# A streaming encoder layer on eight cores: norm sums on GpSimd, a merged softmax denominator, one convolution tap on VectorE, deferred scratch stores and twelve weight slots in buffers that are free early

## The chip, the cores and the metric

The kernel runs on the eight cores of one Trainium2 chip. Each core computes one stream of 8192 frames and two short sample streams of 16 frames; the cores do not talk to each other. The metric is device time in microseconds (us) of the slowest core. The kernel before took 3982.32 us in the median of three runs (3974.52 to 4207.09); the three were 3974.52, 3982.32 and 4207.09 us.

## The reference

One layer is computed, with 1024 model features, eight heads of 128, two key-value heads and 2816 features in the feed-forward part:

```python
h = rms_norm(x, norm_mix_g)                       # mean of squares over 1024 features
u, q, k, v, gl = split(h @ w_in)
u = causal_dwconv(u, width 4)                     # four taps per feature
r = sigmoid(u @ w_a + b_a); i = sigmoid(u @ w_x + b_x)      # block-diagonal, 128 x 128 blocks
a = exp(-8 * r * softplus(-lam))
b = sqrt(1 - a*a) * (i * u);  h_t = a_t * h_{t-1} + b_t     # scan over frames
q = rms_norm(q, q_norm_g); k = rms_norm(k, k_norm_g)        # per head
s = q.k * scale - slope * |distance|              # window: this 64-frame chunk and two before it
p = exp(s); o = (p @ v) / (sum(p) + exp(sink))
mixed = sigmoid(gA) * (y_rnn @ w_rnn_proj) + sigmoid(gB) * (o @ w_attn_proj)
x = x + mixed @ w_out
h2 = rms_norm(x, norm_ffn_g)
a, b = split(h2 @ w_up)
x = x + (gelu(causal_dwconv(a, width 3)) * b) @ w_down
```

Outputs are the new `x` of all streams and the carried states.

## The kernel before

Features lie on the 128 partitions, frames on the free axis. A core's 8192 frames are 16 tiles of 512 frames (tile 0 to tile 15); the 32 sample frames ride along with tile 0 as a second, narrow stream. Every projection is cut into blocks of 128 output features: `mm8` (L635 to L644) multiplies one weight block of up to eight 128x128 squares with the 512 frames, eight matmuls into one PSUM bank. A tile has 118 such blocks of eight and eight of six.

**Stages of a tile.** The front (`front`, L1061) does the first norm (`n1`, L782), the units U (recurrent branch, `u_unit`), K and Q (`qk_unit`), V and A (attention, `att_unit`). The back does `mid` (gates and branch projections), `outp` (output projection and the second norm), `up` (feed-forward with its convolution) and `down`. The front of tile t+1 is run among the back of tile t. Tile 0's own front has nothing to run beside it.

**Order of the work.** Each operation is recorded with a duration from a small table (`t_act`, `t_dve`, `t_pe`), a due value `P.v` and the buffers that it needs. A list scheduler (`schedule`, L155) then lays all operations out in its own model of time, picks buffers from pools, and fixes the order of each engine's queue and the semaphore waits. On the chip every engine goes through its queue strictly in that order. Caps limit how many PSUM banks (`PS`) or `LT` buffers each class of work (front F, back B, short-lived G) may hold.

**Weights.** They lie in DRAM as float32. In tile 0 a weight block is loaded through the POOL queue, which casts to bfloat16 (L626), into a ring of 11 slots, and is then stored by the SP queue as bfloat16 into a scratch in DRAM (L631). In the tiles after that SP loads it from the scratch (L633). Loads into the ring keep one common order over both queues. The activations `x` are double-buffered by tile in `xt`; tile 1's `x` goes into `xt[:, 1]`. `hTa` and `hTb` hold the normed activations for the front and for `up`.

**What the change touches.** The norm sums (`norm_part`, L696): ScalarE squares a 128-feature block of `x` (L699), and TensorE adds its 128 partitions up by a matmul with a matrix of ones (L701); eight such matmuls make one norm. The softmax denominator (`att_unit`, L927): one matmul with ones for each of the two key blocks, L932 being the product with v. The convolution (`conv`, L720): ScalarE writes the first tap with the bias (L723), the columns that reach back into the tile before get an addition (L726, on POOL after tile 0), VectorE adds the other taps (L730).

## Time and profile before

| | us |
|---|---|
| median of three runs | 3982.32 |
| profiled execution, its own time | 3986.18 |
| its span, slowest core (core 4) | 3984.6 |
| spans of the eight cores | 3971.7 to 3984.6 |
| TensorE busy (core 4) | 3846.6 |
| ScalarE / VectorE / GpSimd busy | 2827.6 / 2496.1 / 212.2 |

The profile gives the busy time of each engine, a timeline of instructions, the waits with what ended them, and the DMA queues. PE is TensorE, ACT ScalarE, DVE VectorE, POOL GpSimd, SP the queue that issues most transfers. A matmul's listed length includes its way through the array, so the pace of a chain is read from start to start. The granted clock of TensorE is given as a share of full speed.

### The profile page before, as it was taken

The page shows a single profiled execution, that of the slowest core. Times are in us where ns is not written, and L with a number is a line of the kernel's source. Part 1 is how long each engine was busy: PE and PEld are TensorE (multiplying, and loading weights), DVE is VectorE, ACT ScalarE, POOL GpSimd, SP SyncE. Part 2 cuts the span into 40 slices and gives each one's busy share as a digit, 9 for nine tenths or more (in the row PEclk, how much of TensorE's full clock was granted, in tenths as well). Part 3 has the DMA queues.
Part 4 walks back from the last instruction along what each step waited for, and adds up shares of the span by engine and source line. Part 5 has one row for each costly group of instructions (what it writes and reads, how often), then busy time and mean ns, then how long its engine had stood idle before and what let it go on. Part 6 is the DMA issues. An engine that isn't in the chain of part 4 may idle for free.

```text
span 3984.6 us, 65039 instructions; the slowest of 8 cores (3971.7 to 3984.6 us)
## 1 busy us (share of the span) xinstructions
PE 3846.6 (97%) x18520; PEld 1780.6 (45%) x18892; DVE 2496.1 (63%) x4576; ACT 2827.6 (71%) x4650; POOL 212.2 (5%) x752
## 2 busy tenths in 40 slices
PE   5788999999999999999999999999999999999989
PEld 2344444444444444444444444444444444444434
DVE  5656476574756757576575756757475675757634
ACT  6767577686867768586786867768586776858642
POOL 2111100000000000000000000000000000000000
PEclk8899999999999999999999999999999999999999
DMA  8599845546454554545546455554646555565544
GB/s 181 98 192 196 224 138 154 162 139 184 136 180 140 146 172 137 182 138 171 147 137 186 134 180 139 155 161 139 184 136 181 139 141 179 135 181 140 154 133 141
DMA packets 325196, 626.70 MB, mean 157 GB/s; under 512 B 36784, under 2 KB 55376, under 8 KB 320720
## 3 DMA queue, kind: packets, MB, share of 16 engines
q1 hardware_dynamic: 305984, 588.68, 50.3%
q0 software_dynamic: 18864, 33.82, 6.0%
q8 instruction: 164, 2.69, 0.3%
q14 instruction: 184, 1.51, 0.1%
HBM read 589.54 MB, written 67.09 MB: 165 GB/s over the span
## 4 chain that ended last, share of the span: by engine, by line
PE 91%; DMA 3%; issue 2%; DVE 2%; ACT 1%; SPq 0%; DVEq 0%; ACTq 0%; POOLq 0%; POOL 0%
PE ps L643 83%; PE ps L883 1%; PE ps L701 1%; PE ps L927 1%; PE ps L932 1%; PE ps L913 1%; PE ps L804 1%; DMA ring<-wb 1%; PE ps L849 1%; DMA ring<-wsc 1%; DMA xt<-xp 0%; DVE tt L730 0%; DMA wsc<-ring 0%; DMA yp<-xt 0%; DVE hTb L713 0%
## 5 line engine op out<-in xcount | busy, mean ns | idle before, releaser
L643 PE MATMUL ps<-hTb,ring 128*128 128x512 bf16 x5550 | 1270.1, 380 | 17.5 <-DVE hTb L713 8.2
L643 PE MATMUL ps<-hTa,ring 128*128 128x512 bf16 x4240 | 1006.8, 383 | 35.0 <-DMA ring<-wsc 20.1
L643 PEld LDWEIGHTS ps<-hTb,ring 128*128 128x128 bf16 x5632 | 549.5, 98 | 673.2 <-issue 20.4
L643 PEld LDWEIGHTS ps<-hTa,ring 128*128 128x128 bf16 x4352 | 426.5, 99 | 546.8 <-issue 52.6
L643 PE MATMUL ps<-actb,ring 128*128 128x512 bf16 x2750 | 625.3, 379 | 3.7 <-issue 0.2
L730 DVE SCALAR_TENSOR_TENSOR tt<-ps,prm_s,tt 128x511 f32<-128x511 f32 x704 | 522.9, 745 | 47.8 <-POOL tt L726 23.8
L643 PEld LDWEIGHTS ps<-actb,ring 128*128 128x128 bf16 x2816 | 275.6, 98 | 332.4 <-issue 1.6
L965 ACT ACTIVATE tt<-ps,dv 128x512 f32<-128x512 f32 x256 | 174.0, 680 | 290.2 <-PE ps L643 289.4
L723 ACT ACTIVATE tt<-ps,prm_s 128x512 f32<-128x512 f32 x352 | 271.0, 771 | 121.2 <-PE ps L643 107.8
L1034 DVE TENSOR_TENSOR actb<-ps,tt 128x512 bf16<-128x512 f32 x352 | 239.9, 685 | 169.6 <-PE ps L643 165.7
L806 ACT ACTIVATE fset<-ps,dv 128x512 f32<-128x512 f32 x248 | 157.2, 684 | 195.1 <-PE ps L804 194.6
L730 DVE SCALAR_TENSOR_TENSOR fset<-ps,prm_s,fset 128x511 f32<-128x511 f32 x372 | 276.8, 744 | 29.0 <-POOL fset L726 16.9
L977 DVE TENSOR_TENSOR mq<-ps,tt 128x512 bf16<-128x512 f32 x128 | 87.1, 690 | 280.2 <-ACT tt L969 206.9
L1050 DVE TENSOR_TENSOR xt<-ps,xt 128x512 f32<-128x512 f32 x128 | 88.3, 690 | 247.2 <-PE ps L643 247.2
L643 PE MATMUL ps<-yr,ring 128*128 128x512 bf16 x1006 | 233.9, 380 | 1.0
L643 PE MATMUL ps<-mq,ring 128*128 128x512 bf16 x993 | 229.1, 380 | 3.2 <-DVE mq L987 1.6
L643 PE MATMUL ps<-ya,ring 128*128 128x512 bf16 x992 | 230.4, 379 | 1.8
L1030 ACT ACTIVATE tt<-tt 128x512 f32<-128x512 f32 x352 | 210.1, 623 | 21.2 <-DVE tt L730 18.2
L699 ACT ACTIVATE sq<-xt 128x512 bf16<-128x512 f32 x256 | 154.5, 623 | 69.3 <-DVE xt L999 23.4
L984 DVE TENSOR_TENSOR mb<-ps,tt 128x512 bf16<-128x512 f32 x128 | 88.3, 690 | 149.2 <-ACT tt L969 57.8
L1030 ACT ACT_TABLE_LOAD x139 | 178.3, 1283 | 3.1 <-DVE tt L730 0.6
L916 DVE TENSOR_TENSOR lt<-ps,btab 128x512 f32<-128x512 f32 x254 | 168.1, 683 | 16.8 <-PE ps L913 16.3
(184 smaller groups left out, 4471.5 us busy)
## 6 DMA issues: line engine op xcount, KB each, us to landing
ring<-wsc SPq DMA_DIRECT2D x1770, 256.0 KB, 2.7
xt<-xp SPq DMA_DIRECT2D x64, 512.0 KB, 6.1
yp<-xt SPq DMA_DIRECT2D x32, 1024.0 KB, 5.3
ring<-wb POOLq DMA_DIRECT2D x118, 256.0 KB, 7.3
wsc<-ring SPq DMA_DIRECT2D x118, 256.0 KB, 6.9
ring<-wsc SPq DMA_DIRECT2D x120, 192.0 KB, 2.5
ring<-w POOLq DMA_DIRECT2D x8, 192.0 KB, 7.2
wsc<-ring SPq DMA_DIRECT2D x8, 192.0 KB, 6.7
```

The lines of the kernel that those rows point to most:

```text
L643: fns.append(lambda e, kc=kc: e.matmul(pbuf.t[:, 0:W], lhsT=wbuf.t[:, kc * 128:(kc + 1) * 128], rhs=rhs(k0 + kc), start=start and kc == 0, ...
L699: P.add("act", lambda e: e.activation(out=sqb.t[:, 0:W], in_=s.x(m), func=AF.Square), reads=[s.xk(m)], writes=[sqb], dur=t_act(W))
L723: P.add("act", lambda e: e.activation(out=acc()[:, 0:W], in_=ps.t[:, 0:W], func=AF.Identity, bias=bcol, scale=wcol(ntap - 1)), reads=[ps] ...
L730: P.add("dve", lambda e, k=k: e.scalar_tensor_tensor(out=segv(acc()[:, 0:W], s)[:, :, k:L], in0=segv(ps.t[:, 0:W], s)[:, :, 0:L - k], scal ...
L806: P.add("act", lambda e, pg=pg, col=col, dvc=dvc: e.activation(out=fs.t[0][:, col, 0:W], in_=pg.t[:, 0:W], func=AF.Exp, scale=-1.0, bias=d ...
L916: P.add("dve", lambda e, sp_=sp_, sb=sb, nk=nk, kb=kb: e.tensor_tensor(out=sb.t[0:nk, 0:N].rearrange("p (h q) -> p h q", h=4), in0=sp_.t[0 ...
L965: P.add("act", lambda e, g=g, ps=ps, half=half, m=m, W=W: e.activation(out=g.t[:, 0:W], in_=ps.t[:, 0:W], func=AF.Exp, bias=dv[:, DV_NBG + ...
L977: P.add("dve", lambda e, g=g, ps=ps, s=s, m=m, W=W: e.tensor_tensor(out=s.mq(m), in0=ps.t[:, 0:W], in1=g.t[:, 0:W], op=ALU.mult), reads=[g ...
L984: P.add("dve", lambda e, g=g, ps=ps, mb=mb, W=W: e.tensor_tensor(out=mb.t[:, 0:W], in0=ps.t[:, 0:W], in1=g.t[:, 0:W], op=ALU.mult), reads= ...
L1030: P.add("act", lambda e, g=g, W=W: e.activation(out=g.t[:, 0:W], in_=g.t[:, 0:W], func=AF.Gelu), reads=[g], writes=[g], dur=t_act(W), tset ...
L1034: P.add("dve", lambda e, g=g, ps=ps, s=s, i=i, W=W: e.tensor_tensor(out=s.ac(i), in0=ps.t[:, 0:W], in1=g.t[:, 0:W], op=ALU.mult), reads=[g ...
L1050: P.add("dve", lambda e, s=s, ps=ps, m=m: e.tensor_tensor(out=s.x(m), in0=ps.t[:, 0:s.W], in1=s.x(m), op=ALU.add), reads=[ps, s.xk(m)], wr ...
```

## The change

Six things are done:

- **First norm** (tiles 1 to 15): the squares of the eight blocks are added up by POOL into an `lt` buffer (seven additions of 128x512), and one matmul with ones closes the norm in the place of eight.
- **Second norm** (every tile, and the sample stream): the first six blocks are added by POOL (five additions), then three matmuls follow in the place of eight.
- **Denominator:** where a prompt attention unit has two key blocks, VectorE adds the two probability tiles (bfloat16, 128x512) and one matmul with ones follows in the place of two.
- **First tap of the width-4 convolution** in tile 0 and for the sample stream: on VectorE in the place of ScalarE.
- **Weights of tile 0:** the first twelve of `mid` go into twelve slots that lie in `xt[:, 1]` (eight) and `hTb` (four), outside the common ring order, with a wait until unit U1 of tile 0 is done. Tile 1's `x` can be loaded only when the eight are used up.
- **Scratch stores:** of the blocks from `w_out` on, the fourth of every five is stored in tile 1 and the fifth in tile 2 and not in tile 0. That is 28 stores; 28 blocks are loaded as float32 by POOL again in tile 1, and 14 in tile 2.

The planner's table gets a duration for POOL additions (0.15 us and 0.0018 us per column), TensorE's is 512/2370 us in the place of 512/2400 + 0.003, and the caps of PSUM banks F and G and of `LT` F rise by one.

```diff
@@ -511,12 +515,18 @@
-    PS = Pool("ps", [b[:, :] for b in banks], caps={"B": 4, "F": 3, "G": 3})
+    PS = Pool("ps", [b[:, :] for b in banks], caps={"B": 4, "F": 4, "G": 4})
...
+    xrt = xt[:, 1, :, :].rearrange("p a b -> p (a b)").bitcast(BF16).rearrange("p (a b) -> p a b", a=8)
+    hrt = hTb[:, :, :].rearrange("p a b -> p (a b)").rearrange("p (a b) -> p a b", a=4)
+    RINGX = Pool("ringx", [xrt[:, i, :] for i in range(8)] + [hrt[:, i, :] for i in range(4)],
+                 dsems={q: [P.dsem(f"{q}ringx{i}") for i in range(12)] for q in ("pool",)},
+                 keys=[("x", 1, m) for m in range(8)] + [("hbp", m) for m in range(8)])
...
@@ -615,20 +625,24 @@
     def weight(ti, blk, third=False):
-        buf = Buf(RING)
+        early = ti == 0 and P.cls == "B" and xuse[0] < 12
+        xuse[0] += early
+        buf = Buf(RINGX if early else RING)
...
-        if ti == 0:
-            P.dma(lambda e: e.dma_start(out=buf.t[:, 0:n], in_=src[blk, :, :]), None, reads=XG, writes=[buf], queue="pool", nbytes=128 * n * 4,
-                  ringload=True)
...
+        when = 0 if (blk < 50 and not third) else (0, 0, 0, 1, 2)[blk % 5]
+        if ti <= when:
+            P.dma(lambda e: e.dma_start(out=buf.t[:, 0:n], in_=src[blk, :, :]), None, reads=XG + ([("yrp", 1)] if early else []),
+                  writes=[buf], queue="pool", nbytes=128 * n * 4, ringload=not early)
+            if ti == when:
...
@@ -689,16 +703,30 @@
     def norm_part(s, m):
...
+        last = s.nsum - 1
+        if m == 0 and last > 0:
+            P.add("act", lambda e: e.activation(out=acc.t[:, 0:W], in_=s.x(0), func=AF.Square), reads=[s.xk(0)], writes=[acc],
+                  dur=t_act(W))
+            return
...
+        if m < last:
+            P.add("pool", lambda e: e.tensor_tensor(out=acc.t[:, 0:W], in0=acc.t[:, 0:W], in1=sqb.t[:, 0:W], op=ALU.add),
+                  reads=[sqb, acc], writes=[acc], dur=t_pool(W))
+            return
+        if m == last and last > 0:
+            P.add("pool", lambda e: e.tensor_tensor(out=sqb.t[:, 0:W], in0=acc.t[:, 0:W], in1=sqb.t[:, 0:W], op=ALU.add),
+                  reads=[sqb, acc], writes=[sqb], dur=t_pool(W))
+        P.add("pe", lambda e: e.matmul(nps.t[:, 0:W], lhsT=onesb[:, :], rhs=sqb.t[:, 0:W], start=(m == last), stop=(m == 7)),
...
@@ -720,8 +748,12 @@
+        if s.t == 0 and ntap == 4:
+            P.add("dve", lambda e: e.tensor_scalar(out=acc()[:, 0:W], in0=ps.t[:, 0:W], scalar1=wcol(ntap - 1), scalar2=bcol,
+                                                   op0=ALU.mult, op1=ALU.add), reads=[ps] + DVK, writes=[acckey], dur=t_dve(W))
...
@@ -780,7 +812,7 @@
-        norm_begin(s)
+        norm_begin(s, 8 if s.t > 0 else 1)
@@ -922,11 +954,18 @@
+        if s.id == "p" and len(pts) == 2:
+            pd = Buf(MB)
+            P.add("dve", lambda e: e.tensor_tensor(out=pd.t[:, 0:N], in0=pts[0][0].t[:, 0:N], in1=pts[1][0].t[:, 0:N], op=ALU.add),
+                  reads=[pts[0][0], pts[1][0]], writes=[pd], dur=t_dve2(N) + 0.1)
+            dsrc = [(pd, 128)]
...
@@ -990,7 +1029,7 @@
-            norm_begin(s)
+            norm_begin(s, 6)
```

Three places show what the scheduler makes of it.

TensorE's queue in a middle tile, where the first norm of the next tile stands among `mid` (ps<-yr are branch projections, ps<-hTa gates, ps<-sq,onesb the norm); before:

```order
L643 MATMUL ps<-yr,ring 128x512 x8
L701 MATMUL ps<-sq,onesb 128x512 x3
L643 MATMUL ps<-yr,ring 128x512 x8
L701 MATMUL ps<-sq,onesb 128x512 x2
L643 MATMUL ps<-hTa,ring 128x512 x8
L701 MATMUL ps<-sq,onesb 128x512 x3
L643 MATMUL ps<-hTa,ring 128x512 x8
```

and now:

```order
L657 MATMUL ps<-hTa,ring 128x512 x16
L657 MATMUL ps<-yr,ring 128x512 x8
L729 MATMUL ps<-sq,onesb 128x512
L657 MATMUL ps<-yr,ring 128x512 x8
L657 MATMUL ps<-hTa,ring 128x512 x16
```

Seven matmuls are gone; the one that is left stands where the first three stood, and waits for the last POOL addition.

The POOL queue in tile 0, from the copies that close the front's first part to the next halo work (L1116, L1118 and L1155, L1157 are those copies; ring<-wb are weight loads); before:

```order
L778 TENSOR_TENSOR hcf<-hcf,hct 128x22
L626 DMA ring<-wb 128x1024 x2
L1118 COPY vb<-vb 128x256
L626 DMA ring<-wb 128x1024 x15
L753 TENSOR_TENSOR hcu<-st,prm_s 128x24
```

and now:

```order
L810 TENSOR_TENSOR hcf<-hcf,hct 128x22
L639 DMA ring<-wb 128x1024 x5
L1157 COPY vb<-vb 128x256
L639 DMA xt<-wb 128x1024 x8
L639 DMA hTb<-wb 128x1024 x4
L639 DMA ring<-wb 128x1024 x8
L785 TENSOR_TENSOR hcu<-st,prm_s 128x24
```

The twelve loads into `xt` and `hTb` come right behind the 18 loads of the front, and the ring goes on behind them.

The SP queue in tile 0 (wsc<-ring are scratch stores, ring<-wsc loads for tile 1's front, xt<-xp the load of tile 1's `x`); before:

```order
L631 DMA wsc<-ring 128x1024 x4
L871 DMA ksn<-tt_s 128x32
L631 DMA wsc<-ring 128x1024 x8
L555 DMA xt<-xp 128x1024 x4
L871 DMA ksn<-tt_s 128x32
```

and now:

```order
L645 DMA wsc<-xt 128x1024 x7
L645 DMA wsc<-hTb 128x1024 x4
L645 DMA wsc<-ring 128x1024 x6
L647 DMA ring<-wsc 128x1024
L645 DMA wsc<-ring 128x1024 x4
L565 DMA xt<-xp 128x1024 x4
L645 DMA wsc<-ring 128x1024
```

The load of tile 1's `x` has moved from behind 12 scratch stores to behind 40 of them, into `mid`, and with it tile 1's first norm.

## Rows read from the trace of the kernel before

**Rows 1.** Page, part 1: busy us, share of the span, instructions.

```profile
PE 3846.6 (97%) x18520; PEld 1780.6 (45%) x18892; DVE 2496.1 (63%) x4576; ACT 2827.6 (71%) x4650; POOL 212.2 (5%) x752
```

**Rows 2.** Stretches: length, busy us of each engine, granted clock, DMA share, GB/s.

```profile
20.00:160.00 140.00, 84.13 (x456) 37.25 (x466) 90.45 (x254) 106.35 (x277) 18.83 (x43) 0.78 0.63 132
160.00:460.00 300.00, 266.16 (x1899) 130.91 (x1935) 174.75 (x433) 199.76 (x386) 55.85 (x114) 0.95 0.92 197
460.00:3984.00 3524.00, 3491.07 (x16153) 1610.81 (x16477) 2218.75 (x3864) 2512.41 (x3965) 127.04 (x575) 1.00 0.53 155
```

**Rows 3.** All waits of PE from 470 us on: total us, times, longest.

```profile
PE ps L643 <- DVE hTb L713: 7.2, 1, 7.2
PE ps L643 <- DVE mq L987: 1.6, 1, 1.6
PE ps L701 <- ACT sq L699: 1.5, 1, 1.5
```

**Rows 4.** Groups by line: norm and denominator matmuls (busy, mean ns, idle before).

```profile
L701 PE MATMUL ps<-sq,onesb 128*128 128x512 bf16 x255 | 80.7, 390 | 14.0 <-ACT sq L699 13.9
...
L927 PE MATMUL ps<-pT,onesb 128*128 128x512 bf16 x252 | 75.8, 382 | 6.9 <-ACT pT L919 6.6 <-ACT fset L806 0.2
```

**Rows 5.** PE timeline in a middle tile: start us, length us.

```profile
2124.16 3.62 PE L643 MATMUL ps<-yr,ring 128*128 128x512 bf16 x16
2127.61 3.62 PE L643 MATMUL ps<-hTa,ring 128*128 128x512 bf16 x15
```

**Rows 6.** Longest wait of PE from 160 to 470 us.

```profile
PE ps L643 <- DMA ring<-wsc: 20.1, 5, 10.3
```

**Rows 7.** PE timeline: the chain behind the longest of these waits.

```profile
314.91 3.57 PE L643 MATMUL ps<-hTa,ring 128*128 128x512 bf16 x8 [10.27 <-DMA ring<-wsc]
```

**Rows 8.** DMA, 160 to 460 us: packets, MB, share of 16 engines; us to landing.

```profile
q0 software_dynamic: 13824, 24.65, 57.8%
q1 hardware_dynamic: 18049, 34.00, 33.2%
...
ring<-wb POOLq DMA_DIRECT2D x88, 256.0 KB, 7.3
```

**Rows 9.** DMA, 60 to 160 us.

```profile
q0 software_dynamic: 2000, 3.63, 25.6%
q1 hardware_dynamic: 3311, 6.60, 18.8%
```

**Rows 10.** Waits of the SP queue, 160 to 480 us.

```profile
SPq L357 <- DMA ring<-wb: 189.3, 77, 16.5
...
SPq L357 <- DMA kso<-ck: 8.2, 1, 8.2
```

**Rows 11.** ScalarE groups, 20 to 160 us.

```profile
L723 ACT ACTIVATE actb<-ps,prm_s 128x32 f32<-128x32 f32 (+1 forms) x12 | 5.9, 496 | 0.0
...
L699 ACT ACTIVATE sq<-xt 128x512 bf16<-128x512 f32 x8 | 5.0, 624 | 1.4 <-DMA xt<-xp 1.4
...
L723 ACT ACTIVATE fset<-ps,prm_s 128x512 f32<-128x512 f32 x4 | 3.1, 763 | 0.0
```

**Rows 12.** VectorE groups, whole span.

```profile
L999 DVE TENSOR_TENSOR xt<-ps,xt 128x512 f32<-128x512 f32 x128 | 88.3, 690 | 98.4 <-PE ps L643 97.4 <-PE ps L701 1.0
...
L827 DVE TENSOR_TENSOR fset<-fset 128x512 f32<-128x512 f32 x124 | 85.0, 685 | 28.2 <-ACT fset L825 27.9
...
L987 DVE TENSOR_TENSOR mq<-mq,mb 128x512 bf16<-128x512 bf16 x128 | 54.4, 425 | 12.2 <-DVE mb L984 1.4
```

**Rows 13.** POOL groups, whole span.

```profile
L726 POOL TENSOR_TENSOR tt<-tt,hcf 128x2 f32<-128x2 f32 x330 | 68.0, 206 | 1281.2 <-ACT tt L723 1281.2
...
L1118 POOL COPY vb<-vb 128x256 bf16<-128x256 bf16 x15 | 9.4, 627 | 83.9 <-PE ps L932 73.0 <-ACT vb L886 10.9
...
L774 POOL TENSOR_TENSOR hcf<-st,prm_s 128x44 f32<-128x44 f32 x17 | 4.6, 271 | 4.6 <-DVE st L734 4.5 <-POOL hct L776 0.2
```

**Rows 14.** POOL timeline: the 18th weight load of tile 0.

```profile
57.09 0.53 POOL L626 DMA_DIRECT2D ring<-wb  x1 [2.41 <-PE ps L804]
```

More of the change, by code:

```diff
@@ L722, in conv @@
         nh = ntap - 1
-        P.add("act", lambda e: e.activation(out=acc()[:, 0:W], in_=ps.t[:, 0:W], func=AF.Identity, bias=bcol, scale=wcol(ntap - 1)),
-              reads=[ps] + DVK, writes=[acckey], dur=t_act(W, 2))
+        if s.t == 0 and ntap == 4:
+            P.add("dve", lambda e: e.tensor_scalar(out=acc()[:, 0:W], in0=ps.t[:, 0:W], scalar1=wcol(ntap - 1), scalar2=bcol,
+                                                   op0=ALU.mult, op1=ALU.add), reads=[ps] + DVK, writes=[acckey], dur=t_dve(W))
+        else:
+            P.add("act", lambda e: e.activation(out=acc()[:, 0:W], in_=ps.t[:, 0:W], func=AF.Identity, bias=bcol,
+                                                scale=wcol(ntap - 1)), reads=[ps] + DVK, writes=[acckey], dur=t_act(W, 2))
         if s.id == "s" or s.t > 0:
@@ L924, in att_unit @@
         lt = sbf(LT, s)
+        if s.id == "p" and len(pts) == 2:
[3 more added lines that the diff above has]
+            dsrc = [(pd, 128)]
+        else:
+            dsrc = [(pt, nk) for (pt, vv, vk, nk) in pts]
         fns = []
-        for i, (pt, vv, vk, nk) in enumerate(pts):
+        for i, (pt, nk) in enumerate(dsrc):
             fns.append(lambda e, pt=pt, nk=nk, i=i: e.matmul(den.t[:, 0:N], lhsT=onesb[0:nk, :], rhs=pt.t[0:nk, 0:N],
-                                                             start=(i == 0), stop=(i == len(pts) - 1)))
-        P.add("pe", fns, reads=[p[0] for p in pts] + ["onesb"], writes=[den, lt], dur=len(fns) * t_pe(N))
+                                                             start=(i == 0), stop=(i == len(dsrc) - 1)))
+        P.add("pe", fns, reads=[p[0] for p in dsrc] + ["onesb"], writes=[den, lt], dur=len(fns) * t_pe(N))
         fns = []
```

22 lines of the change are left out of this document (13 added, 9 removed).

## The prediction

> **What bounds the kernel now.** I read the page first. PE is busy 97% of the span and ACT 71% [rows 1], so a saving counts in full only where PE would otherwise wait for nothing. Then the stretches [rows 2]: they fall into three stages. Up to 160 us, tile 0's front runs alone: PE is busy 84 of 140 us, at a mean granted clock of 0.78, and ACT 106. From 160 to 460 us, tile 0's back with tile 1's front: PE is busy 266 of 300, and the DMA engines 92%. From 460 us on, fifteen tiles: PE is busy 3491 of 3524 us at the full clock, DMA 53%. The list of waits says how hard the third stage is bound: in 3500 us PE waits three times, 10.3 us together [rows 3]. There the time is the number of columns that PE streams; in the first two it is something else, and each has to be priced by itself.
>
> **Matmuls taken away.** The first norm loses 7 matmuls of 512 columns per tile, the second 5, the denominators 8. In tiles 1 to 15 that is 20 x 15 = 300. (All in all 311; the groups they come from are [rows 4].) The price is not the listed mean of 0.38 to 0.39 us, which includes the way through the array; in a chain 16 of them start in 2127.61 - 2124.16 = 3.45 us, 0.2157 us each [rows 5]. 300 x 0.2157 = **64.7 us**. They lie on the path, since PE has nothing to wait for there. Tile 0 loses 11 more, 2.4 us, worth this only if PE is the bound there too. What replaces them lies beside: per tile 12 additions on POOL, which is nearly idle in this stage (127 of 3524 us [rows 2]), and 8 additions on VectorE at 0.425 us [rows 12], 3.4 us in a tile of about 235 in which VectorE works 148 (2219/15). If that cover went, the same additions would come back through a late sum, which is a rival below.
>
> **The POOL addition** is not in the trace at 512 columns. From below: two-input POOL operations take 0.206 us at 2 columns and 0.271 at 44 [rows 13], 1.55 ns per column, so 0.99 us at 512. From above: the copy of 256 columns takes 0.627 us [rows 13]; twice that is 1.25. I take 1.1, near the first, the same kind of operation; the planner books 1.07, so the order on PE is laid out about right. The Trainium skill, GPSIMD Engine Reference, section 3.1, measures about 2.6 cycles per element for a two-input addition and advises VectorE for such work; at 1.2 GHz that gives an estimate of 1.11 us and a dispatch, and the sum would be about 2 us less by it. No row here is as wide.
>
> **Tile 0's front.** ACT works 106 of 140 us [rows 2], 76%, and the rest are chains that pass through it. Taken off it: the first taps, 5.9 + 3.1 = 9.0 us, and the 5.0 us of squares of tile 1's first norm [rows 11], which now comes in `mid`, since its `x` is loaded later. Added: one early gate, three operations that I bound by 0.76 each, 2.3 us. Net 11.7 us less. VectorE gets 8 taps of 0.69 [rows 12], 5.5 us and some narrow ones, and loses tile 1's norm, about as much; it is at 65% here. Of the 11.7 I count ACT's share, 76%: **8.9 us**. From below nothing, if the chain through ACT and VectorE is as long as before (the tap costs 0.69 there and not 0.76); from above 20, if the raised caps let two units overlap more.
>
> **Tile 0's back.** PE idles 33.8 of 300 us; 20.1 of it waits for loads of tile 1's weights from the scratch, in five waits [rows 6]. After each the clock is at half: 8 matmuls are listed at 3.57 us [rows 7], as many as 16 take at the full clock (3.62 [rows 5]), 1.7 us lost, four times, 6.7 us. Why the loads are late: a weight load takes 0.578 x 300 / 96 = 1.81 us of all 16 engines, a store 0.332 x 300 / 34.0 x 0.262 = 0.77 us [rows 8], together 2.6 us, while PE uses a block in 1.73 us and the sample's eight narrow matmuls. The DMA work of the stage is 91% of 300, 273 us, against 266 us of PE work. The change takes out of this stage 12 loads and 12 stores (31 us: the 12 slots are filled right after the front's 18th load, which is issued at 57 us [rows 14], in a stretch where DMA is busy 44% [rows 9]) and 28 stores (22 us), and puts in tile 1's `x`, 2.1 MB, 6 us. 273 - 47 = 226 us of DMA work against some 260 of PE: PE becomes the bound. Of 20.1 + 6.7 I count three quarters, **20 us**. The remainder stays because SP still waits 8.2 us for one copy of the sample cache in the midst of it, and for weights to land [rows 10]. Ends: 0 and 26.8. The early gate may stand on PE before its weight has landed; the first load behind the 18th has some 20 us for that, so nothing.
>
> **What is paid back.** In tiles 1 and 2, 42 blocks come as float32 again and 28 stores follow: 42 x (1.81 - 0.77) + 28 x 0.77 = 65 us of DMA work in 470 us that have 47% free; hidden, but POOL and SP each wait in order, so 2 us (0 to 10). Sums late by 0.03 us times four: 2 us with the rounding to whole chains.
>
> **Sum.** 64.7 + 2.4 + 8.9 + 20 - 4 = 92 us. The profiled execution took 3986.2 us (its span 3984.6 and 1.6 around it), so 3894; it lies 3.9 above the median of the runs shown, so the forecast is **3890 us**, 2.3% less.
>
> **Rivals.**
> A (0.68): as above, 3865 to 3912.
> B (0.19): tile 0's back stays as long, because its waits come from SP's order and not from the amount of DMA work. For it: SP spends 189 us waiting for weights to land, and the 8.2 us behind one copy stand right ahead of the 10.27 us stall [rows 7, 10]. Against it: loads of weights land after 7.3 us there [rows 8], with the engines full. Then 64.7 + 2.4 + 5 remain: 3986 - 72 - 4 = about 3912.
> C (0.05), slower than before: the sum on POOL is the new wait. PE's one norm matmul stands where the first three stood, and the four additions behind the last four squares must be over. ScalarE makes those squares in 0.62 us each [rows 11], so POOL sets the pace: PE is late by 4 x (a - 1.07) per tile, a being the time of one addition. It eats the whole 92 us at 6.1 us per tile, a = 2.6 us; at 3 us the kernel takes 4006. Both ends of my bound speak against that.
> D (0.05): VectorE and POOL get in each other's way. As a mechanism here: each of those four additions waits for one VectorE operation with two SBUF inputs, 0.685 us [rows 12]; 2.7 us per tile, 41 in all, 3931. The Trainium skill, SBUF — State Buffer, section "Who interferes with whom", has the rule: a VectorE instruction with two SBUF inputs and a GpSimd instruction that reads SBUF cannot run together, and the second blocks for the first's whole length. In the stretch of the first norm most VectorE work has one input in PSUM, as the first row of [rows 12] has, so few additions would meet one; no row here shows one that did.
> E (0.03): tiles 1 and 2 stall behind POOL's weight loads, 42 times 1 us: 3932.
>
> **How the numbers follow.** 2% of the time before is 80 us, about what a measurement of this kernel can tell from no change; 3903 is the border. A lies below it in all but a twentieth, B in a seventh, C to E above: faster 0.68, within 2% 0.30, slower 0.02. The range takes A whole, B, and the ends of front and back: 3862 (20 and 26.8 us, nothing paid back: 114 us, and a little for the pace) to 3930.
>
> **What would show it.** Right: in the third stage PE's matmuls are fewer by 20 per tile and its waits stay near 10 us; 512-column POOL additions of 1.0 to 1.25 us; the wait of PE for ring<-wsc in tile 0 falls from 20 to under 7 us, and DMA there to about 85%; the front ends some 9 us earlier. Wrong: PE waits at the norm matmul for POOL (C, D); tile 0's stalls stand where they stood (B); or new waits for ring<-wb in tiles 1 and 2 (E).

## The result, and the profile after

The changed kernel took 3927.3 us (median of 4 runs, 3925.4 to 3929.5). Against the kernel before it is 0.9872 of its time, 95% interval 0.9848 to 0.9895: about 51 us less, 1.3%, where 92 us were forecast. The profiled execution fell from 3986.2 to 3928.2 us, 58.0 less, its span from 3984.6 to 3926.6. (Now and then a die runs at a lower granted clock for part of a run; such runs, the 4207.09 us before among them, are left out of every ratio and median here, so the time before in the ratio is 3978.4 us, midway between 3974.52 and 3982.32.)

The page of the changed kernel, part 1, columns as in [rows 1]:

```profile
PE 3799.2 (97%) x18576; PEld 1746.4 (44%) x18576; DVE 2589.6 (66%) x4718; ACT 2809.7 (72%) x4638; POOL 462.7 (12%) x984
```

The stretches, columns as in [rows 2], cut at the same points of the program: tile 0's front, its back, the rest.

```profile
20.00:144.20 124.20, 77.48 (x438) 34.34 (x439) 89.75 (x256) 88.53 (x242) 23.81 (x52) 0.77 0.86 176
144.20:438.80 294.60, 266.97 (x1957) 131.22 (x1956) 190.53 (x462) 211.23 (x407) 71.19 (x124) 0.97 0.81 165
438.80:3920.00 3481.20, 3449.15 (x16172) 1579.22 (x16168) 2296.00 (x3975) 2500.82 (x3966) 356.73 (x787) 1.00 0.55 159
```

In the long stretch PE is busy for all but 32 us. The list of its waits there, from 438.8 us on (total us, times, longest), answers to [rows 3] and shows what is new. (In the changed file L657 are the chains, L643 before; L720 the squares, L729 the norm's matmuls, L741 its scaling; L723 and L727 POOL's additions; L1004 and on the gates.)

```profile
PE ps L657 <- DVE hTb L741: 18.1, 15, 7.2
PE ps L657 <- DVE ya L982: 3.5, 13, 0.3
PE ps L729 <- DVE mq L1016: 2.4, 1, 2.4
PE ps L729 <- POOL sq L727: 2.3, 1, 2.3
PE ps L966 <- DVE mb L959: 2.3, 2, 1.2
PE ps L657 <- DVE mq L1026: 1.6, 1, 1.6
PE ps L729 <- ACT sq L720: 1.1, 1, 1.1
PE ps L657 <- DVE st L868: 0.5, 1, 0.5
```

From 10.3 us in three waits they have become 31.8 in 35. The longest, 7.2 us for hTb, was there before (it is in the last tile); the others under hTb are 14 of 0.78 us on the mean.

Four marks on PE's timeline cut the run so that every kernel can be compared: F, the first matmul of tile 0's mixer projection (the end of the front); U1 and U3, the first matmul on hTb in tiles 1 and 3; and P, the period of a steady tile between two such matmuls (the shortest that recurs). The gain by these cuts, in us of the profiled runs:

| stretch | before | after | gain | forecast |
|---|---|---|---|---|
| to F | 159.0 | 144.2 | 14.8 | 8.9 |
| F to U1 | 392.4 | 387.1 | 5.3 | 20 + 2.4 + 4.3 (one tile's 20 matmuls) = 26.7 |
| U1 to U3, two tiles | 474.1 | 474.0 | 0.1 | 8.6 - 4 = 4.6 |
| U3 to the last matmul | 2953.1 | 2915.1 | 38.0 | 12 x 4.31 = 51.8 |
| P | 237.02 | 234.07 | 2.95 | 4.31 |

The front gave more than forecast, all the rest less. The most is missing in tile 0's back (21 us) and in the steady tiles (14).

### The profile page after: what moved, and what is told of

It reads as the page before. It is cut to its first block, busy times and chain, and to the rows that moved or that the text cites. A ratio compares the mean times of both kernels' runs of the same rounds, so it can differ in the third digit from the quotient of the medians.

```text
span 3926.6 us, 65567 instructions; the slowest of 8 cores (3904.2 to 3926.6 us)
## 1 busy us (share of the span) xinstructions
PE 3799.2 (97%) x18576; PEld 1746.4 (44%) x18576; DVE 2589.6 (66%) x4718; ACT 2809.7 (72%) x4638; POOL 462.7 (12%) x984
## 4 chain that ended last, share of the span: by engine, by line
PE 86%; DVE 5%; DMA 3%; ACT 3%; issue 2%; POOL 0%; SPq 0%; DVEq 0%; ACTq 0%; POOLq 0%
PE ps L657 80%; DVE hTb L741 2%; PE ps L915 1%; DMA xt<-xp 1%; PE ps L971 1%; PE ps L836 1%; PE ps L945 1%; DMA yp<-xt 1%; PE ps L966 1%; PE ps L881 1%; DVE fset L762 1%; DMA ring<-wsc 1%; ACT L978 0%; DMA ring<-wb 0%; PE ps L729 0%
## 5 line engine op out<-in xcount | busy, mean ns | idle before, releaser
L657 PE MATMUL ps<-hTb,ring 128*128 128x512 bf16 x5632 | 1268.3, 379 | 27.5 <-DVE hTb L741 18.1
L657 PE MATMUL ps<-hTa,ring 128*128 128x512 bf16 x4304 | 998.1, 383 | 22.2 <-DMA ring<-wsc 9.0
L657 PEld LDWEIGHTS ps<-hTb,ring 128*128 128x128 bf16 x5632 | 546.7, 98 | 693.2 <-issue 44.1
L657 PEld LDWEIGHTS ps<-hTa,ring 128*128 128x128 bf16 x4304 | 420.9, 98 | 529.2 <-issue 39.1
L657 PE MATMUL ps<-actb,ring 128*128 128x512 bf16 x2816 | 632.5, 380 | 0.1
L657 PEld LDWEIGHTS ps<-actb,ring 128*128 128x128 bf16 x2816 | 275.7, 98 | 332.6 <-issue 3.3
L1004 ACT ACTIVATE tt<-ps,dv 128x512 f32<-128x512 f32 x256 | 173.7, 678 | 270.3 <-PE ps L657 270.3
L723 POOL TENSOR_TENSOR lt<-lt,sq 128x512 f32<-128x512 f32 x154 | 179.7, 1167 | 620.6 <-ACT sq L720 612.6
L657 PE MATMUL ps<-ya,ring 128*128 128x512 bf16 x1024 | 234.4, 379 | 0.0
L657 PE MATMUL ps<-mq,ring 128*128 128x512 bf16 x1024 | 227.0, 379 | 1.6 <-DVE mq L1026 1.6
L657 PE MATMUL ps<-yr,ring 128*128 128x512 bf16 x976 | 223.0, 379 | 0.0
L758 POOL TENSOR_TENSOR tt<-tt,hcf 128x2 f32<-128x2 f32 x330 | 75.7, 229 | 1185.3 <-ACT tt L755 1184.9
L951 ACT ACTIVATE pT<-lt 128x512 bf16<-128x512 f32 x254 | 155.9, 623 | 48.8 <-DVE lt L948 46.5
```

Of the source, the lines that this page charges most:

```text
L657: fns.append(lambda e, kc=kc: e.matmul(pbuf.t[:, 0:W], lhsT=wbuf.t[:, kc * 128:(kc + 1) * 128], rhs=rhs(k0 + kc), start=start and kc == 0, ...
L723: P.add("pool", lambda e: e.tensor_tensor(out=acc.t[:, 0:W], in0=acc.t[:, 0:W], in1=sqb.t[:, 0:W], op=ALU.add), reads=[sqb, acc], writes=[ ...
L951: P.add("act", lambda e, sb=sb, pt=pt, nk=nk: e.activation(out=pt.t[0:nk, 0:N], in_=sb.t[0:nk, 0:N], func=AF.Exp), reads=[sb], writes=[pt] ...
L1004: P.add("act", lambda e, g=g, ps=ps, half=half, m=m, W=W: e.activation(out=g.t[:, 0:W], in_=ps.t[:, 0:W], func=AF.Exp, bias=dv[:, DV_NBG + ...
```

## The experiments

All marks at one place; what each run showed is told below it. Ratios are to the kernel before, run on the same chip.

| run | ratio (95%) | F | U1 | U1 to U3 | P |
|---|---|---|---|---|---|
| before | 1 | 159.0 | 551.4 | 474.1 | 237.02 |
| changed | 0.9872 (0.9848 to 0.9895) | 144.2 | 531.3 | 474.0 | 234.07 |
| e1 narrow sums | 0.9873 (0.9857 to 0.9888) | 144.2 | 530.3 | 475.6 | 234.07 |
| e2 norm 2 on PE | 0.9869 (0.9848 to 0.9891) | 143.0 | 526.8 | 472.1 | 234.21 |
| e3 no early slots | 0.9856 (0.9839 to 0.9874) | 143.8 | 528.3 | 473.2 | 234.07 |
| e4 four early slots | 0.9883 (0.9866 to 0.9899) | 142.6 | 534.8 | 470.3 | 234.07 |
| e5 no early, three squares | 0.9817 (0.9778 to 0.9856) | 144.7 | 525.6 | 478.2 | 233.35 |
| e6 two denominator matmuls | 0.9887 (0.9850 to 0.9925) | 142.7 | 520.7 | 474.7 | 235.4 to 236.5 |
| e7 norm 1 on PE | 0.9907 (0.9871 to 0.9943) | 143.2 | 526.4 | 478.2 | 235.58 |
| e8 no deferred stores | 0.9885 (0.9832 to 0.9938) | 143.7 | 532.4 | 468.1 | 234.07 |
| e9 denominators from tile 2 | 0.9858 (0.9835 to 0.9882) | 143.8 | 528.5 | 476.6 | 234.07 |
| e10 tap on ScalarE | 0.9877 (0.9860 to 0.9894) | 143.4 | 529.2 | 478.7 | 234.08 |
| e11 caps as before | 0.9884 (0.9868 to 0.9899) | 140.5 | 521.1 | 477.7 | 235.09 |
| e12 four parts undone | 0.9847 (0.9827 to 0.9868) | 141.9 | 537.8 | 466.8 | 233.35 |
| f1 tap and caps as before | 0.9936 (0.9920 to 0.9953) | 157.4 | 538.5 | 481.7 | 235.09 |
| f2 tap, caps, costs alone | 0.9974 (0.9964 to 0.9984) | 146.6 | 537.8 | 474.1 | 237.02 |
| f3 down projection not deferred | 0.9846 (0.9815 to 0.9876) | 146.1 | 524.5 | 467.5 | 233.36 |
| f4 the same, den from tile 2 | 0.9833 (0.9817 to 0.9850) | 145.1 | 524.7 | 468.7 | 233.35 |
| g1 tile 0's sums on PE | 0.9901 (0.9867 to 0.9935) | 143.7 | 545.1 | 469.1 | 233.36 |
| g2 tile 0's sums on VectorE | 0.9847 (0.9825 to 0.9870) | 143.4 | 537.7 | 469.5 | 233.36 |

The ratios of most runs overlap. P is the same to 0.02 us in ten tiles in a row of the changed kernel, so differences in it are read from the profile. In some profiles other tiles are longer than P, in e1 by up to 2.0 us and in e6 by up to 1.1; P says nothing of these. F and U1 come from one profile each, and every edit also gives the planner another order. How much that alone does is not known; e9 to e11 show U1 8 us apart for edits that don't touch tile 0's weights, and g1 and g2, further below, 13 and 20 us. So a difference in U1 of that size shows no cause by itself.

### The steady tiles: the second norm (e1, e2)

e1 keeps every instruction's place and makes the sum of the second norm short:

```
-        W = s.W
+        W, NW = s.W, (s.W if s.nsum == 8 else 8)
...   in both additions:
-  out=acc.t[:, 0:W], in0=acc.t[:, 0:W], in1=sqb.t[:, 0:W]
+  out=acc.t[:, 0:NW], in0=acc.t[:, 0:NW], in1=sqb.t[:, 0:NW]
```

(The addition that closes the sum writes `sqb` and is cut in the same way.)

> As the changed kernel, but the five GpSimd additions of the second norm work on 8 of 512 columns; the sum of the other columns is left out. The order on every engine is the same. Theory 1 (the sum is late: additions of 1.17 us that also meet VectorE operations with two SBUF inputs): PE's wait for hTb in the third stage, 18.1 us in the changed kernel, falls to under 4 us, and the whole is 14 to 20 us shorter, 3907 to 3913 us. Theory 2 (the place of the norm's matmuls in PE's order and the squares set the wait): the wait stays at 15 us or more, and the time within 4 us of 3927.

The wait for hTb from 700 us on is 17.4 us (changed kernel 17.5) and the time 3927.9 us, as theory 2 has it. The first theory, the forecast's rivals C and D carried over from the first norm to the second, falls: neither the 1.16 us of an addition nor its meeting with VectorE sets the wait. Where the wait is, is on PE's timeline. Changed kernel, a middle tile (start us, length us, engine, line, operation):

```profile
2161.24 1.91 PE L915 MATMUL ps<-wvs,hTa 128*128 128x256 bf16 x16
2162.99 1.89 PE L657 MATMUL ps<-hTa,ring 128*128 128x512 bf16 x8
2164.71 0.60 PE L729 MATMUL ps<-sq,onesb 128*128 128x512 bf16 x2
2165.14 1.91 PE L915 MATMUL ps<-wvs,hTa 128*128 128x256 bf16 x16
2166.89 0.38 PE L729 MATMUL ps<-sq,onesb 128*128 128x512 bf16 x1
...
2175.60 6.63 PE L657 MATMUL ps<-hTb,ring 128*128 128x512 bf16 x30 [0.78 <-DVE hTb L741]
```

and ScalarE's square between, of the same tile, with the same columns:

```profile
2165.19 0.63 ACT L720 ACTIVATE sq<-xt 128x512 bf16<-128x512 f32 x1 [0.24 <-PE ps L729]
```

The sum over six squares is done at 2163.41 (POOL's last addition, shown at the end), but the next norm matmul stands on PE behind a chain of eight and comes at 2164.71. Only then does a buffer for the eighth square come free, that square ends at 2165.8, and its matmul stands behind 16 more: 2166.89. From there to the first matmul on hTb it is 8.7 us (logarithm, exponential, eight scalings of 0.67 us on VectorE), and PE has 7.9 us of other work for it. With the narrow sums PE stands as before:

```profile
2169.92 0.59 PE L729 MATMUL ps<-sq,onesb 128*128 128x512 bf16 x2
...
2180.81 5.56 PE L657 MATMUL ps<-hTb,ring 128*128 128x512 bf16 x24 [0.77 <-DVE hTb L741]
```

and the same square waits longer, 1.17 us, for the same buffer:

```profile
2170.40 0.63 ACT L720 ACTIVATE sq<-xt 128x512 bf16<-128x512 f32 x1 [1.17 <-PE ps L729]
```

e2 gives the five matmuls back to PE:

```
-            norm_begin(s, 6)
+            norm_begin(s, 1)
```

> The changed kernel with the second norm's sum back on TensorE: 8 matmuls in place of 3 in every tile, and no GpSimd addition for it. 5 x 16 matmuls of 0.2157 us are 17.3 us. Theory 1 (the GpSimd sum is late and disturbs VectorE): the hTb wait of 18.1 us falls under 4 us and gives it back, 3925 to 3932 us. Theory 2 (the sum on GpSimd costs nothing that another order does not): 3940 to 3946 us.

The wait for hTb is only the last tile's 7.2 us (which "under 4 us" in both expectations had left out). P is 234.21 and the time 3928.5, with 5 x 15 more matmuls in tiles 1 to 15. Taking them away has brought 234.21 - 234.07 = 0.14 us per tile in place of 1.08. The first theory of e2 named the right size for the wrong reason; e1 excludes the reason.

### The early slots (e3, e4)

```
e3:  -        early = ti == 0 and P.cls == "B" and xuse[0] < 12
     +        early = False
e4:  +        early = ti == 0 and P.cls == "B" and xuse[0] < 4
```

> The changed kernel without the twelve early slots: all weights of tile 0 go through the ring. Theory 1 (the early slots hold up the load of tile 1's x and leave GpSimd's queue idle for 44 us, so they give back what they bring): 3922 to 3930 us, with tile 1's x loaded earlier and the matmul of the first norm of tile 1 not waiting; the wait for ring<-wsc rises from 9 to 12 or more. Theory 2 (they carry the relief of tile 0's back as predicted, 31 of 53 us of DMA work): 3936 to 3942 us.

The time of e3 is 3923.6 us, its profiled run 3925.5; U1 comes 3.0 us earlier. That is theory 1's time, though the ratios overlap, and tile 1's x is loaded at 51 us in place of 172, as it says. The norm matmul of tile 1 no longer waits there either (2.80 us in the changed kernel, at 190.1). One sign fails: the wait for ring<-wsc did not rise to 12 us, but fell to 7.5. In the changed kernel two queues stand still while PE works through the twelve slots. Of SP's waits from 100 to 180 us (total us, times, longest):

```profile
SPq L357 <- PE ps L657: 47.6, 2, 37.2
```

Of POOL's from 120 to 180 us:

```profile
POOL ring L639 <- PE ps L657: 50.5, 3, 44.3
```

No slot of the ring comes free then, and SP's queue stands at tile 1's x, which needs the place of the slots. So the DMA engines have nothing to do for 26 us, and run full afterwards (stretches of the changed kernel, columns as in [rows 2]):

```profile
144.20:170.00 25.80, 25.12 (x186) 12.29 (x185) 15.35 (x41) 18.77 (x47) 0.00 (x0) 0.98 0.01 2
170.00:200.00 30.00, 27.20 (x212) 13.27 (x209) 11.85 (x26) 20.91 (x52) 13.30 (x17) 0.94 0.90 184
200.00:240.00 40.00, 35.19 (x266) 18.39 (x265) 23.95 (x53) 28.55 (x62) 8.26 (x17) 1.00 0.96 194
```

Without the slots the DMA share from 144 to 170 us is 0.59. The 31 us of loads and stores were moved ahead, and some 26 us of idle DMA engines came in their place.

> The changed kernel with four early slots, those in hTb, and none in the place of tile 1's x. Theory 1 (the slots in x are what holds up the load of tile 1's x): 3 to 10 us shorter than the changed kernel, 3917 to 3924 us. Theory 2 (DMA work of tile 0 is what counts): 8 loads and stores of 2.6 us come back, of which some 5 to 10 us show: 3932 to 3937 us.

The run doesn't test its first theory: the planner takes the first four slots, and these lie in the place of tile 1's x, not in hTb. SP still waits 22.6 us there. The time is 3931.4 us, nothing gained.

### The other removed matmuls (e6, e7)

```
e6:  -        if s.id == "p" and len(pts) == 2:
     +        if False:
e7:  -        norm_begin(s, 8 if s.t > 0 else 1)
     +        norm_begin(s, 1)
```

> The changed kernel with the attention denominators as before: two matmuls, no VectorE addition. 8 matmuls of 0.2157 us per tile come back, 1.73 us. Theory 1 (removed matmuls in the middle of a front count in full): period 234.07 to 235.8 us, time 3950 to 3956 us. Theory 2 (the VectorE addition has lengthened the attention chain, so part of the gain went into waits): period 234.3 to 235.2 us, time 3932 to 3945 us.

P is not as even as elsewhere: 235.4 in its shortest tiles, 235.80 on the mean of eleven, that is 1.3 to 1.7 us of the 1.73 that 8 matmuls cost. Theory 1 for P, or nearly. The time, 3938.2 us, falls under theory 2, because U1 comes 10.6 us earlier.

> The changed kernel with the first norm's sum on TensorE as before: 8 matmuls, no GpSimd addition for it. 7 matmuls per tile come back, 1.51 us. Theory 1 (in steady tiles they count in full, in tiles 1 and 2 the sum on GpSimd made PE wait 2.3 us each): period 235.6 us, tiles 1 and 2 no longer than now, 238.4 and 237.9; time 3942 to 3948 us. Theory 2 (as with the second norm, the matmuls only fill a gap): period within 0.3 of 234.07, time 3923 to 3931 us.

P is 235.58, 1.51 us more per tile: 7 x 0.2157 to the hundredth. The time is 3944.6 us. Theory 1 for P. But U1 to U3 is not the same as in the changed kernel: it is 4.2 us longer, and the matmuls are 3.0 of that. So the sum on GpSimd is not what those two tiles lose by.

### The deferred stores (e8, f3)

```
e8:  -        when = 0 if (blk < 50 and not third) else (0, 0, 0, 1, 2)[blk % 5]
     +        when = 0
```

> The changed kernel with all scratch stores in tile 0, as before. 28 stores of 0.77 us, 22 us of DMA work, go back into tile 0's back, and 42 float32 loads of 1.81 us leave tiles 1 and 2. Theory 1 (GpSimd's queue is what tiles 1 and 2 lose by: its weight loads stand ahead of the sums): tiles 1 and 2 fall from 238.4 and 237.9 to 235 to 236 us, tile 0's back grows by 0 to 4: 3921 to 3927 us. Theory 2 (the stores are the relief of tile 0's back that was forecast): its waits for ring<-wsc grow from 9 to 15 us or more, tiles 1 and 2 stay above 237: 3933 to 3940 us.

Tiles 1 and 2 are at the steady period, 234.07 each, 5.8 us less from U1 to U3. In the profile PE's matmuls end 4.2 us earlier than the changed kernel's (3916.1 against 3920.3), and U1 comes 1.1 later. These are the signs of theory 1; its reason is another matter. Its four timed runs lie between 3923.8 and 3967.4, so its ratio says little.

ScalarE's waits for x in tiles 1 and 2 (442 to 920 us; total us, times, longest) say how the deferral hurts: the sums come late because the squares do. In the changed kernel:

```profile
ACT sq L720 <- DMA xt<-xp: 6.6, 2, 3.7
ACT lt L716 <- DMA xt<-xp: 5.1, 2, 2.6
```

Without deferral there is only this one:

```profile
ACT sq L720 <- DMA xt<-xp: 0.3, 1, 0.3
```

The squares of the next tile's first norm wait for the next x. It is loaded at the end of a tile, beside the blocks of the down projection, and in ScalarE's queue gates stand behind the waiting square. f3 tests it on a better base (e5, below) and defers no block of the down projection:

```
-        when = 0 if (blk < 50 and not third) else (0, 0, 0, 1, 2)[blk % 5]
+        when = 0 if (blk < 50 or blk >= 102 or third) else (0, 0, 0, 1, 2)[blk % 5]
```

> The kernel without early slots and with the second norm's sum over three squares (steady period 233.35, tiles 1 and 2 238.4 and 239.8), in which only the stores of the up projection's weights are deferred, 18 of them, and no block of the down projection, beside whose loads the next x is loaded. Theory 1 (the float32 loads collide with the load of the next x at the end of the tile, and the squares wait): tiles 1 and 2 come to 233.4 to 235 us each, time 3897 to 3905 us. Theory 2 (any float32 load on GpSimd's queue holds up the sums, wherever it stands): 237 us or more each, time 3907 to 3914 us.

The edit defers 20 blocks, 18 of the up projection and two of the output projection. The two tiles take 234.13 and 233.36 us in place of e5's 238.42 and 239.76: theory 1, 10.7 us, with 30 float32 loads still on POOL's queue. Whether the next x is late because its transfer shares the DMA engines with these loads or because SP comes to it later is not separated. The time, 3916.0 us, misses the forecast and is not below e5's 3913.6; that one rests on two runs 11 us apart. In f4, which has the same deferral, PE's matmuls end at 3902.3 us, 9.2 before e5's 3911.5.

### Fewer squares in the sum (e5)

```
-        early = ti == 0 and P.cls == "B" and xuse[0] < 12
+        early = False
...
-            norm_begin(s, 6)
+            norm_begin(s, 3)
```

> The changed kernel without the early slots and with the second norm's sum over only three squares on GpSimd (2 additions, 6 matmuls in place of 5 additions and 3 matmuls). Theory 1 (in the steady tiles the last matmul of the second norm comes too late for the scaling behind it, because its squares wait for buffers that only the first norm matmul frees; with six matmuls the buffers come free earlier): the wait for hTb of 0.78 us per tile goes, the period falls from 234.07 to 233.3 to 233.8 us although 3 more matmuls run, and the time is 3910 to 3918 us. Theory 2 (PE's order between the two stages fixes the wait whatever the sum): the period is 234.7 (three matmuls more), the time 3928 to 3933 us.

P is 233.35 us and the wait for hTb is gone, with three matmuls more per tile. Theory 1. Its timeline at the same place:

```profile
2156.70 0.59 PE L729 MATMUL ps<-sq,onesb 128*128 128x512 bf16 x2
2157.13 1.91 PE L915 MATMUL ps<-wvs,hTa 128*128 128x256 bf16 x16
2158.88 0.38 PE L729 MATMUL ps<-sq,onesb 128*128 128x512 bf16 x1
2159.09 1.89 PE L657 MATMUL ps<-hTa,ring 128*128 128x512 bf16 x8
2160.82 0.59 PE L729 MATMUL ps<-sq,onesb 128*128 128x512 bf16 x2
...
2170.55 8.80 PE L657 MATMUL ps<-hTb,ring 128*128 128x512 bf16 x40
```

The norm's last matmul starts at 2161.0, 4.3 us behind the last chain of the output projection (which ends at 2156.7); in the changed kernel it is 5.7 us (2161.24 to 2166.89). That is 1.3 us, more than the wait of 0.78, and the chain on hTb follows without a wait in brackets. P is also 0.86 us below e2's, with only two matmuls fewer, 0.43 us: part of the gain is this kernel's other order, in which e2's waits for ya, the attention output (2.7 us in ten, 1152 to 3700 us), are gone as well. The time of e5, 3913.6 us, rests on two runs, 3908 and 3919.

### Tap and caps (e10, e11, f1, f2)

```
e10: -        if s.t == 0 and ntap == 4:
     +        if False:
e11: -    ... caps={"B": 4, "F": 4, "G": 4})     -    ... caps={"F": 4, "B": 3})
     +    ... caps={"B": 4, "F": 3, "G": 3})     +    ... caps={"F": 3, "B": 3})
f1:  both
f2:  both as changed, and: when = 0; early = False; norm_begin(s, 1) twice; if False: (denominators)
```

> The changed kernel with the first tap of tile 0's convolution on ScalarE, as before. Theory 1 (the tap is most of the front's gain of 14.8 us, as 8.9 was forecast): the first matmul of tile 0's mixer projection starts at 151 to 155 us in place of 144.2, time 3932 to 3939 us. Theory 2 (the raised caps, by which more units of the front are under way at a time, carry it): 143 to 148 us, time 3925 to 3931 us.

> The changed kernel with the two buffer caps of the front (PSUM 3, long temporaries 3) as before. Theory 1 (the tap carries the front's gain): the first matmul of the mixer projection at 144 to 148 us, time 3926 to 3934 us. Theory 2 (the caps carry it): 151 to 156 us; and with a G cap of 3 the denominators and norms wait for banks, so the period rises over 234.3; time 3934 to 3960 us.

F stays at 143.4 without the tap and at 140.5 without the caps: neither alone carries it. For F that is theory 2 of e10 and neither theory of e11; the times, 3934.5 and 3936.1, are 3.5 and 2 us above the ranges of theory 2 of e10 and theory 1 of e11, to which F comes nearest. The caps matter elsewhere: P is 235.09 without them (e11's theory 2), and PE's waits from 1152 to 3700 us have a new first row (total us, times, longest):

```profile
PE ps L657 <- DVE ya L982: 12.9, 10, 1.3
```

Beside the other parts of the change the raised caps are worth 1.02 us per tile, which the forecast did not price at all. By themselves they bring nothing there: f2, next, has them and the old P.

> The changed kernel with the tap on ScalarE and the two caps as before. Each alone left the front's end at 143.4 and 140.5 us. Theory 1 (they stand in for each other: either alone gives the front its gain): the first matmul of tile 0's mixer projection at 152 to 159 us. Theory 2 (neither makes the gain, it comes from the planner's new cost of a matmul and from the other parts): 139 to 146 us. Steady period 235.1 as with the caps alone; time by theory 1 3944 to 3956, by theory 2 3934 to 3942 us.

> Only the tap, the caps and the planner's costs of the change: all sums on TensorE, no denominators' addition, no early slots, no deferred stores. Theory 1 (these carry the front's gain by themselves): mixer projection from 141 to 146 us, the first matmul on hTb of tile 1 at 533 to 541 us (before: 551.4, changed: 531.3), steady period 237.0, time 3962 to 3971 us. Theory 2 (the front's gain needs one of the sums or the denominators): 152 us or later, time 3974 to 3982 us.

Without both F is 157.4, with them alone 146.6: theory 1 in both, they stand in for each other. The planner's new cost of a matmul is in f1 too, so it is not what moves F. f1 misses its time by 3 us. f2 misses its time too: 3975.0 us against 3986.1 before, 11 less, though its U1 is where it was expected. f2 has P and U1 to U3 of the kernel before; so tap, caps and costs alone move U1 by 13.6 us, and everything else in the change only by 6.5 more, of which one tile's matmuls are 4.3.

### Tile 0's back (e9, e12, f4, g1, g2)

```
e9:  -        if s.id == "p" and len(pts) == 2:
     +        if s.id == "p" and len(pts) == 2 and s.t >= 2:
e12: e3 + e8 + e9, and norm_begin(s, 3)
f4:  f3 + e9
g1:  f4, and: norm_begin(s, 3 if t > 0 else 1); norm_begin(s, 8 if s.t > 1 else 1)
g2:  f4, and in both additions:
     -  P.add("pool", ...
     +  P.add(("dve" if (s.t == 0 or (s.t == 1 and s.nsum == 8)) else "pool"), ...
```

> The changed kernel with the denominators' VectorE addition from tile 2 on only; tiles 0 and 1 have two matmuls per unit, as before. Theory 1 (the addition lengthens tile 1's front, which runs inside tile 0's back, so it costs there what it brings elsewhere): the first matmul of tile 1's third part (on hTb) starts at 519 to 524 us in place of 531.3, the steady period stays 234.07, time 3914 to 3920 us. Theory 2 (the short stage of the run with two matmuls everywhere was a chance of its other order): 528 us or later, time 3924 to 3930 us.

U1 is 528.5, P unchanged, the time 3928.3 us: theory 2. Up to U1 it has nearly the work of e6, so most of what e6 gained there was its other order.

> The changed kernel without early slots, with all stores in tile 0, with the second norm's sum over three squares and the denominators' addition from tile 2 on. Theory 1 (the four losses add up): the first matmul on hTb of tile 1 at 518 to 524 us, tiles 1 and 2 at the steady period of 233.4, time 3893 to 3901 us. Theory 2 (the DMA work of tile 0's back, with early loads and deferred stores back in it, sets its length): 526 to 532 us there, time 3902 to 3911 us.

P and tiles 1 and 2 are as expected, but U1 is 537.8 and the time 3923.8 us, worse than either theory said, with 17.7 us of waits for loads from the scratch. Against f4, which differs only in the 20 deferred stores, U1 is 13.0 us later. That speaks for deferred stores as a relief of tile 0's back when there are no early slots; with them (e8 against the changed kernel) they bring 1.1 us. It does not show it, since g2, below, moves U1 as far with no store more or less.

> As the kernel with the up projection's stores deferred, with the denominators' addition from tile 2 on only. Theory 1 (the addition lengthens tile 1's front inside tile 0's back; 10.6 us without it everywhere, 2.8 without it in tiles 0 and 1): the first matmul on hTb of tile 1 3 to 10 us earlier than in that kernel, time 3890 to 3900 us. Theory 2 (those were other orders by chance): within 2 us or later, time 3900 us or more.

U1 524.7 against f3's 524.5, the time 3916.1 us: theory 2, again an order. It takes 0.9833 of the time before, its profiled run 3910.5 us against 3928.2 of the changed kernel; only e5's ratio is lower. Its interval ends at 0.9850, just inside that of the changed kernel; the two were not timed side by side.

> The kernel of the run before (no early slots, three-square sum, only the up projection's stores deferred, denominators from tile 2), with the two norms that fall into tile 0's back, the second of tile 0 and the first of tile 1, summed on TensorE. 2 + 7 matmuls more, 1.9 us. Theory 1 (the sums on GpSimd stand behind its float32 weight loads there, and PE waits for them; this is what ate the DMA relief): the wait of the norm matmul for GpSimd, 2.5 us, goes, and the first matmul on hTb of tile 1 comes at 516 to 522 us in place of 524.7; time 3903 to 3912 us. Theory 2 (PE waits there for loads, and the sums' wait only overlaps it): 525 to 530 us, time 3912 to 3920 us.

> The same base, with the additions of these two norms on VectorE in place of GpSimd: no more matmuls, 9 additions of 0.68 us on VectorE. Theory 1 (GpSimd's queue of weight loads is what the sums wait for): the wait for GpSimd goes, first matmul on hTb of tile 1 at 515 to 521 us; time 3902 to 3911 us. Theory 2 (the loads are the bound): 524 to 530 us, time 3911 to 3920 us.

Both fall, and so does the theory that the sums on GpSimd ate the relief: U1 comes 20.4 and 13.0 us later, and the times are 3935.4 and 3922.8 us, beyond what either theory gave. The 2.5 us of wait for GpSimd that they speak of is not at these two norms at all: in f4 it stands at 453.9 us, at tile 2's first norm, which neither edit touches. PE's longest wait from 144 to 525 us (total us, times, longest) in f4:

```profile
PE ps L657 <- DMA ring<-wsc: 10.9, 4, 4.5
```

In g1:

```profile
PE ps L657 <- DMA ring<-wsc: 20.6, 6, 7.0
```

In g2:

```profile
PE ps L657 <- DMA ring<-wsc: 16.2, 3, 9.2
```

The waits for weights are back at the level of [rows 6]. Why the planner's order without those additions brings them back is not settled.

## Why the forecast was too high

**The matmuls, 64.7 us forecast.** The unit price was right: 0.2157 us, shown to the hundredth where the matmuls come back in the first norm (e7), and for the denominators 1.3 to 1.7 of 1.73 us (e6). The step that failed is "They lie on the path, since PE has nothing to wait for there", for the second norm. Its five matmuls filled PE while the norm's own chain ran; taken away, they gave 0.14 us of 1.08 per tile, some 14 us less than forecast over tiles 1 to 15, and 0.78 us per tile stands in the profile as a wait for hTb. e5, with six matmuls in another order, has no such wait and the shortest P of all, so the place of these matmuls counts as much as their number. While the first norm is summed, PE has the mixer's chains to go on with; behind the second norm the up projection needs all of hTb at once. That difference was visible in the program. Of the 1.36 us that a steady tile gave too little, 0.94 lie here, up to 0.4 at the denominators (e6) and none at the first norm (e7). Without the raised caps the change would have given 1.9 us per tile and not 2.95 (e11).

**Tile 0's back, 20 us forecast.** The premise held: PE's wait for ring<-wsc fell from 20.1 us [rows 6] to 9.0, and the DMA share from 0.92 [rows 2] to 0.81. The kernels with neither the early slots nor the deferral wait 18.5 us (f2) and 17.7 (e12) for it, with one of the two 9.7 (e8) and 7.5 (e3); g1 and g2, with 20.6 and 16.2 in spite of the deferral, are the exceptions. What failed is "PE becomes the bound": from 144.2 to 438.8 us, PE's waits of the changed kernel begin with

```profile
PE ps L657 <- DMA ring<-wsc: 9.0, 3, 5.6
PE ps L729 <- POOL sq L727: 4.4, 2, 2.8
PE ps L971 <- ACT pT L951: 3.5, 1, 3.5
PE ps L657 <- DVE st L766: 2.9, 3, 1.5
PE ps L657 <- DVE yr L870: 2.6, 1, 2.6
```

In all its waits there sum up to 27.7 us, before (159.0 to 461.4 us) to 31.7: of 11.1 us that the weights gave, 7 went into other waits. And the share of 0.81 is a mean over 26 us of nothing and, as 0.81 x 294.6 / 268.8, 0.89 over the rest, so the engines were nearly as full as before once they ran. The longest wait for weights that remained is rival B's mechanism, given 0.19: a load behind stores in SP's queue. SP's timeline of the changed kernel (start us, length us):

```profile
240.89 13.88 SPq L645 DMA_DIRECT2D wsc<-ring  x4
254.86 0.38 SPq L647 DMA_DIRECT2D ring<-wsc  x1
```

and PE's, for the chain that needs this load:

```profile
261.75 3.35 PE L657 MATMUL ps<-hTa,ring 128*128 128x512 bf16 x8 [5.65 <-DMA ring<-wsc]
```

The four stores wait for float32 loads to land (15.7 us of SP's time from 238 to 256), the load of tile 1's weight stands behind them, and PE waits 5.65 us for it. [rows 10] showed the 189 us that SP waits for such landings, and the forecast set them aside because the engines were full.

The 6.7 us for the clock rest on "After each the clock is at half", which holds for three of the five waits before and not for the two short ones. The kernel before (start us, length us):

```profile
212.12 1.89 PE L643 MATMUL ps<-hTa,ring 128*128 128x512 bf16 x8 [0.95 <-DMA ring<-wsc]
232.30 3.40 PE L643 MATMUL ps<-hTa,ring 128*128 128x512 bf16 x8 [2.86 <-DMA ring<-wsc]
```

In the changed kernel one of the three waits, that of 5.65 us, is followed by such a slow chain.

What the parts of the DMA relief bring: early slots (e8 against e12, which also differ in the second norm's sum and in tile 1's denominators) 5.4 us, deferral alone (f4 against e12) 13.0, both (the changed kernel against f2, less 4.3 for a tile's matmuls) 2.2. These are differences of single profiles with other orders in them, and g1 and g2 show that an order can cost 13 to 20 us; so how the 21 us that are missing here divide between idle DMA engines, SP's order and PE's order stays open. Shown are the 26 us of idle DMA engines and the load behind the stores. (Rival B's own sum has a slip: 3986 - 72 - 4 is 3910.)

**The front, 8.9 us forecast, 14.8 measured.** The sign and the rough size held, the reason did not, so the size was luck: it was worked out as ScalarE's share of the work taken off. e10, e11 and f1 show that the tap or the caps, either without the other, bring the front its gain; what limit they both lift is not shown. Leaving the taps on ScalarE costs the front nothing as long as the caps are raised (e10), and with both as before F is only 1.6 us earlier (f1), though tile 1's squares have left the front there too. The forecast's upper end of 20 named the caps.

**What is paid back, 4 us forecast.** Tiles 1 and 2 lose 5.8 us to the deferral from U1 to U3 (e8), but not because POOL's loads hold up the sums, as rival E had it: the additions wait for the squares, and these for the next x, which lands late. The forecast's 2 us (0 to 10) had the right edit, but not the load of x among what it delays.

**POOL's addition** was forecast at 1.0 to 1.25 us and took 1.17 us on the mean, 1.156 in the median. Rivals C and D have no price in P: e7 takes the first norm's additions away, and P grows by just the seven matmuls; e1 removes nearly all of the length of the second norm's, and P stays.

## What to carry to other kernels

An instruction taken off the busiest engine is worth its duration only if the engine has other work at that place; ask for each group what comes next on that engine and when its operands are ready, above all just ahead of a stage that starts with a full dependency. A transfer moved ahead can be worth nothing if the slots that it fills keep the queue behind it from issuing. Price every number in a diff: the raised caps, which bring a steady tile nothing alone, were worth about as much beside the other parts as the five matmuls were forecast to be.
